# Out projection by pairs of row tiles, with the second norm, transposes and router logits moved between its matmuls

## The edit

The out projection goes through four pairs of row tiles, each pair through both blocks of columns. The weight chunks are therefore loaded and split four times (64 chunks instead of 16), each for two row tiles (6 matmuls). From the chunk with index 3 on, DVE makes the low part of every odd chunk and POOL that of every even one. The norm, the transposes, the copy and the logits of a pair stand in the engines' lists among the work of the next pair, as do the stores of its rows; only the last pair's come after the matmuls. The router's weights are padded from 20 to 32 columns; the eight matmuls of a pair's logits write four groups of 32 rows of PSUM, two matmuls to a group, and a small matmul with a selection matrix adds the four groups and transposes the result. The bias is padded too and is added to the first group alone.

```diff
+    c[:, K_SEL:K_END] = np.arange(NG + NE)[None, :] == p % 32
...
-        blocks += [(f"wo{b}", "M", [cols(w["w_out"], b * BANK, BANK)]) for b in range(2)]
+        OUT = [(p, c) for p in range(NT // 2) for c in range(2)]
+        blocks += [(f"wo{p}{c}", "M", [cols(w["w_out"], c * BANK, BANK)]) for p, c in OUT]
...
+        def dve_splits(c):
+            return c >= first_out + NH - 1 and chunks[c][1] % 2 == 1
+        def wait_lo(eng, c):
+            if dve_splits(c):
+                eng.wait_ge(lo_dve_ready, sum(dve_splits(n) for n in range(c + 1)))
+            else:
+                eng.wait_ge(lo_ready, sum(not dve_splits(n) for n in range(c + 1)))
...
+        for p, c in OUT:
+            for s in range(2):
+                bk.use(("wo", p, c, s), 2 * c + s)
         for t in range(NT):
...
+            bk.use(("n2T", t), 4, 2)
+        for p in range(NT // 2):
+            bk.use(("rt", p), 6)
+        bk.use(("lgt",), 7)
...
-                    sp.wait_ge(lo_ready, c - NR + 1)
+                    wait_lo(sp, c - NR)
...
+            def store_rows(t):
+                bk.wait_read(sp, ("wo", t // 2, 1, t % 2))
                 sp.dma_start(h_dram[t * P:(t + 1) * P, :], h_sb[:, t, :]).then_inc(h_stored, 16)
                 sp.wait_ge(n2_done, t + 1)
                 sp.dma_start(n2_dram[t * P:(t + 1) * P, :], xres[:, t, :]).then_inc(n2_stored, 16)
+            for j, (p, c) in enumerate(OUT):
+                for k in range(KT):
+                    load_chunk(first_out + j * KT + k)
+                    if j == 0 and k == 4:
+                        sp.wait_ge(mix_lo, 16)
+                    if j == 0 and k >= 4:
+                        for t in range(2 * k - 8, 2 * k - 6):
+                            sp.dma_start(xres[:, t, :], w["x"][t * P:(t + 1) * P, :]).then_inc(xres_in[t], 16)
+                    if p and c == 1 and k == 4:
+                        store_rows(2 * p - 2)
+                        store_rows(2 * p - 1)
+                if j == 0:
+                    sp.dma_start(g2b[:], w["norm2_g"].partition_broadcast(P)).then_inc(rt_in, 16)
+                    sp.dma_start(w_rt[:], w["w_rt"].rearrange("(k p) n -> p k n", p=P)).then_inc(rt_in, 16)
+                    sp.dma_start(b_rt[:], w["b_rt"].unsqueeze(1)).then_inc(rt_in, 16)
+            store_rows(NT - 2)
+            store_rows(NT - 1)
...
+            def turn_rows2(t):
+                name = ("n2T", t)
                 pe.wait_ge(n2_done, t + 1)
-                bk.wait_free(pe, ("n2T", t))
+                bk.wait_free(pe, name)
                 for k in range(KT):
...
+                    last = tr(ps[:, bk.col(name) + k * P:bk.col(name) + (k + 1) * P], xres[:, t, k * P:(k + 1) * P], ident)
+                bk.filled(last, name)
+            def logits(p):
+                name = ("rt", p)
+                bk.wait_free(pe, name)
+                for t in range(2 * p, 2 * p + 2):
+                    bk.wait_read(pe, ("n2T", t))
+                for k in range(KT):
+                    g = slice(k % 4 * 32, k % 4 * 32 + 32)
+                    last = mm(bank(name, 2 * P)[g, :], w_rt[:, k, :], n2T[p % 2][:, :, k * P:(k + 1) * P], start=k < 4, stop=k >= 4)
+                bk.filled(last, name)
+            def turn_logits(p):
+                bk.wait_read(pe, ("rt", p))
+                if p == 0:
+                    bk.wait_free(pe, ("lgt",))
+                for t in range(2 * p, 2 * p + 2):
+                    last = mm(bank(("lgt",))[:, t * (NG + NE):(t + 1) * (NG + NE)], lgT[:, t * P:(t + 1) * P], cst[:, K_SEL:K_END],
+                              start=t == 0, stop=t == NT - 1, skip_group_check=True)
+                return last
+            def rows_out_gemm(j, p, c):
+                for k in range(KT):
+                    n = first_out + j * KT + k
+                    wait_lo(pe, n)
+                    if j == 0:
+                        pe.wait_ge(mix_lo, 2 * (k + 1))
+                    for s in range(2):
+                        name = ("wo", p, c, s)
+                        if k == 0:
+                            bk.wait_free(pe, name)
+                        t = slice((2 * p + s) * P, (2 * p + s + 1) * P)
+                        last = three(bank(name), (n_hi[:, k, t], n_lo[:, k, t]), (w_hi[n % NH][:], w_lo[n % NH][:]), k == 0, k == KT - 1)
+                        if k == KT - 1:
+                            bk.filled(last, name)
+                        elif s == 1:
+                            last.then_inc(chunk_used, 1)
+                    if p and c == 0 and k == 4:
+                        if p == 1:
+                            pe.wait_ge(rt_in, 48)
+                        turn_rows2(2 * p - 2)
+                    if p and c == 0 and k == 6:
+                        turn_rows2(2 * p - 1)
+                    if p and c == 1 and k == 2:
+                        logits(p - 1)
+            for j, (p, c) in enumerate(OUT):
+                rows_out_gemm(j, p, c)
+            for p in range(NT // 2 - 1):
+                turn_logits(p)
+            turn_rows2(NT - 2)
+            turn_rows2(NT - 1)
+            logits(NT // 2 - 1)
+            bk.filled(turn_logits(NT // 2 - 1), ("lgt",))
...
+            def square_first(t):
+                bk.wait_read(act, ("wo", t // 2, 0, t % 2))
                 A(n2sq[:, 0:BANK], h_sb[:, t, 0:BANK], ACT.Square, accum_out=small[:, 280 + t:281 + t]).then_inc(h_half_sq, 1)
                 act.wait_ge(h_half_sq, t + 1)
-            for t in range(NT):
-                bk.wait_read(act, ("wo1", t))
+            def square_second(t):
+                bk.wait_read(act, ("wo", t // 2, 1, t % 2))
                 A(n2sq[:, BANK:], h_sb[:, t, BANK:], ACT.Square, accum_out=small[:, 296 + t:297 + t]).then_inc(h_sq, 1)
                 act.wait_ge(h_sq, t + 1)
...
+            def keep_n2T(t):
+                name = ("n2T", t)
                 bk.wait_full(act, name)
-                bk.read(A(lgT[:, g * BANK:(g + 1) * BANK], bank(name)[0:NG + NE, :], ACT.Identity, bias=b_rt[:]), name)
+                bk.read(nc.scalar.copy(n2T[t // 2 % 2][:, t % 2, :], ps[:, bk.col(name):bk.col(name) + D]), name)
+            def keep_logits(p):
+                name = ("rt", p)
+                bk.wait_full(act, name)
+                bk.read(A(lgT[:, 2 * p * P:(2 * p + 2) * P], bank(name, 2 * P), ACT.Identity, bias=b_rt[:]), name)
+            for j, (p, c) in enumerate(OUT):
+                for k in range(KT):
+                    hi(first_out + j * KT + k + NH - 1)
+                    if c == 1 and k in (1, 2):
+                        square_first(2 * p + k - 1)
+                    if p and c == 0 and k in (0, 1):
+                        square_second(2 * p - 2 + k)
+                    if p and c == 0 and k == 6:
+                        keep_n2T(2 * p - 2)
+                    if p and c == 1 and k == 0:
+                        keep_n2T(2 * p - 1)
+                    if p and c == 1 and k == 6:
+                        keep_logits(p - 1)
+            for t in (NT - 2, NT - 1):
+                square_second(t)
+            for t in (NT - 2, NT - 1):
+                keep_n2T(t)
+            keep_logits(NT // 2 - 1)
...
-            for bi in range(2):
-                for t in range(NT):
-                    name = (f"wo{bi}", t)
+            def add_rows_of(p, c):
+                for s in range(2):
+                    name, t, cs = ("wo", p, c, s), 2 * p + s, slice(c * BANK, (c + 1) * BANK)
                     bk.wait_full(dve, name)
-                    cs = slice(bi * BANK, (bi + 1) * BANK)
-                    if bi == 0:
+                    if c == 0:
                         dve.wait_ge(xres_in[t], 16)
                     bk.read(V.tensor_tensor(h_sb[:, t, cs], xres[:, t, cs], bank(name), ALU.add), name)
-                    if bi == 1 and t >= 3:
-                        if t == 3:
+            def lo(c):
+                if c < len(chunks) and dve_splits(c):
+                    dve.wait_ge(hi_ready, c + 1)
+                    V.tensor_tensor(w_lo[c % NH][:], w_raw[c % NR][:], w_hi[c % NH][:].bitcast(F32), ALU.subtract).then_inc(lo_dve_ready, 1)
+            for j, (p, c) in enumerate(OUT):
+                for k in range(KT):
+                    if j and k == 0:
+                        add_rows_of(*OUT[j - 1])
+                    lo(first_out + j * KT + k + NH - 1)
+                    if p and c == 0 and k in (3, 5):
+                        t = 2 * p - 2 + (k == 5)
+                        if t == 0:
                             dve.wait_ge(rt_in, 48)
...
+                        bk.wait_read(dve, ("wo", t // 2, 1, t % 2))
+                        norm2(t)
+            add_rows_of(*OUT[-1])
+            for t in (NT - 2, NT - 1):
+                bk.wait_read(dve, ("wo", t // 2, 1, t % 2))
                 norm2(t)
...
-                if c >= len(chunks):
+                if c >= len(chunks) or dve_splits(c):
...
+            def rstd2(t):
```

(76 more changed lines are left out.)

## The computation

```python
y_att = att.reshape(B, S, ATT_Q_W) @ w_att_branch[l]
y_ret = (jax.nn.silu(r_gate) * ret.reshape(B, S, RET_V_W)) @ w_ret_branch[l]
mixed = jax.nn.sigmoid(g_att) * y_att + jax.nn.sigmoid(g_ret) * y_ret
h = h + mixed @ w_out[l]                      # out projection, 1024 x 1024
n2 = rms_norm(h, norm2_g[l])
g_logits = n2 @ w_group + b_group             # 4 columns
e_logits = n2 @ w_er + b_er                   # 16 columns
# top group, top two of its experts, then SwiGLU experts on the rows of n2
h = h + hierarchical_moe(n2, ...)
```

## Baseline

| | us |
|---|---|
| median of 3 runs (lowest, highest) | 1695.18 (1694.76, 1698.31) |
| span of the profiled execution | 1696.8 |
| PE busy in it | 1513.2 (89%) |
| DVE, ACT, POOL busy | 1002.7, 701.3, 619.9 |
| share of the chain that ended last: PE, DVE, DMA, ACT | 72%, 8%, 7%, 4% |

### Its profile

How to read it: one execution, slowest core, us unless ns; L and a number is a source line. 1 busy time by engine, 2 the same in 40 slices (tenths; PEclk the granted TensorE clock), 3 DMA queues, 4 the chain that set the end, 5 groups by cost and what they waited for, 6 DMA issues and landing times.

```text
span 1696.8 us, 20193 instructions
## 1 busy us (share of the span) xinstructions
PE 1513.2 (89%) x7262; PEld 1240.6 (73%) x7262; DVE 1002.7 (59%) x1466; ACT 701.3 (41%) x1144; POOL 619.9 (37%) x429
## 2 busy tenths in 40 slices
PE   6989999998998979999999999999965988888870
PEld 6877898876987855776888788888724777777760
DVE  3249999999995677661000033372146777777764
ACT  5247212544235356762222233331224656666630
POOL 2310223344232341001222233222214888878844
PEclk9999999998999979999999999999976999999995
DMA  5200221131211122102112144434137776947478
GB/s 184 59 19 1 50 47 42 32 106 44 69 44 32 50 75 75 51 13 72 47 50 75 59 138 144 148 101 179 54 149 251 251 266 228 347 145 233 159 249 297
DMA packets 83486, 196.50 MB, mean 116 GB/s; under 512 B 10574, under 2 KB 32334, under 8 KB 81102
## 3 DMA queue, kind: packets, MB, share of 16 engines
q1 hardware_dynamic: 68430, 146.67, 26.7%
q0 software_dynamic: 11232, 40.90, 6.8%
q10 hardware_dynamic: 3744, 7.87, 1.2%
HBM read 198.55 MB, written 40.89 MB: 141 GB/s over the span
## 4 chain that ended last, share of the span: by engine, by line
PE 72%; DVE 8%; DMA 7%; issue 5%; ACT 4%; POOL 3%; ACTq 0%; POOLq 0%; SPq 0%; DVEq 0%
PE ps L649 20%; PE ps L650 20%; PE ps L651 20%; DMA e_x<-n_dram,rows_now 5%; PE ps L848 3%; DVE dist L1357 2%; PE ps L838 2%; POOL e_lo L1848 2%; PE ps L904 1%; DMA t_y<-y_dram,slot 1%; PE ps L865 1%; PE ps L777 1%; ACT e_hi L1259 1%; ACT junk L1079 1%; DMA xin<-in_x 1%
## 5 line engine op out<-in xcount | busy, mean ns | idle before, releaser
L1696 POOL TENSOR_TENSOR w_lo<-w_raw,w_hi 128x512 fp32r<-128x512 f32 (+1 forms) x160 | 216.8, 1358 | 696.1 <-ACT w_hi L969 695.5
L969 ACT CAST w_hi<-w_raw 128x512 fp32r<-128x512 f32 (+1 forms) x160 | 97.4, 614 | 500.4 <-PE ps L651 465.4
L649 PE MATMUL ps<-w_hi,n_hi 128*128 128x512 f32 (+2 forms) x704 | 244.9, 348 | 8.7 <-POOL w_lo L1696 6.8
L650 PE MATMUL ps<-w_lo,n_hi 128*128 128x512 f32 (+2 forms) x704 | 243.1, 345 | 0.0
L651 PE MATMUL ps<-w_hi,n_lo 128*128 128x512 f32 (+2 forms) x704 | 243.1, 345 | 0.0
L1470 DVE TENSOR_TENSOR a_lo<-a_raw,a_hi 128x1024 fp32r<-128x1024 f32 x32 | 40.1, 1255 | 291.1 <-ACT a_hi L1210 290.9
L1259 ACT CAST e_hi<-e_raw 128x2048 fp32r<-128x2048 f32 x93 | 174.6, 1912 | 85.1 <-PE ps L651 69.2
L1624 DVE TENSOR_TENSOR e_lo<-e_raw,e_hi 128x2048 fp32r<-128x2048 f32 x62 | 174.7, 2820 | 25.9 <-ACT e_hi L1259 25.8
L1394 DVE MAX8 small<-dist 128x8 f32<-128x384 f32 (+5 forms) x192 | 171.8, 895 | 6.6
L649 PE MATMUL ps<-n_hi,w_hi 128*128 128x512 f32 x448 | 175.6, 392 | 0.0
L650 PE MATMUL ps<-n_lo,w_hi 128*128 128x512 f32 x448 | 174.7, 390 | 0.0
(11 more groups left out here) (247 smaller groups left out, 2886.3 us busy)
## 6 DMA issues: line engine op xcount, KB each, us to landing
e_raw<-in_w_gate SPq DMA_DIRECT2D x62, 512.0 KB
e_raw<-in_w_up SPq DMA_DIRECT2D x62, 512.0 KB
e_raw<-in_w_down SPq DMA_DIRECT2D x31, 1024.0 KB
w_raw<-in_w_in SPq DMA_DIRECT2D x72, 256.0 KB, 2.7
y_dram<-e_y POOLq DMA_DIRECT2D x31, 512.0 KB, 5.6
a_raw<-att_dram SPq DMA_DIRECT2D x16, 512.0 KB, 3.5
a_raw<-ret_dram SPq DMA_DIRECT2D x16, 512.0 KB, 3.4
w_raw<-in_w_in SPq DMA_DIRECT2D x40, 128.0 KB, 2.4
```

The lines of the kernel that those rows point to most:

```text
L649: mm(out, a[0], b[0], start=first, stop=False, skip_group_check=skip)
L650: mm(out, a[0], b[1], start=False, stop=False, skip_group_check=skip)
L969: nc.scalar.copy(w_hi[c % NH][:, :width], w_raw[c % NR][:, :width]).then_inc(hi_ready, 1)
L1696: G.tensor_tensor(w_lo[c % NH][:, :width], w_raw[c % NR][:, :width], w_hi[c % NH][:, :width].bitcast(F32), ALU.subtract).then_inc(lo_ready, 1)
```

## Timing with the edit

The edit cost 1.6% of the run time.

| | before | after |
|---|---|---|
| median, us | 1695.20 | 1723.52 |
| lowest and highest, us | 1694.76, 1698.31 | 1719.94, 1725.75 |
| ratio to before (95% interval) | | 1.0158 (1.0137 to 1.0179) |
| profiled execution: its time, its span, us | 1698.31, 1696.8 | 1719.94, 1718.1 |
| first matmul of the projection to its last, us | 87.2 | 130.5 |

The page after, in 40 slices of 43.0 us; slices 27 to 30 (1117 to 1289 us) hold the changed part.

The account below looks back on a forecast made before the run. The prediction took PE to bound the projection, and a chain of norm, transposes, copies and logits matmuls, not PE throughput, to bound the tail. Its terms, -20 + 8 + 20 + 6 = +14 us, gave 1709 us, range 1700 to 1720.

Parts of the forecast that it names:

- tail, 34.1 us before: After the projection's last matmul: only the last pair's chain of norms, transposes, copies and logits remains, about 14 us, removing 20 us.
- transposes and logits between the matmuls: In the projection: the other pairs' transposes, six times 1 us, and logits, three times about 0.7 us, add 8 us.
- first block waits for its chunks: First pair's start: chunks held by the mix, then by residual rows, gain and router's weights in the queue; PE loses 20 us.
- clock after gaps, hand-over, stores: In the projection: a slower clock after gaps, waits at each chunk and row stores between loads add some 6 us.

## Afterwards

### Why the prediction had the direction and missed the size

The main cause of the slowdown: with pairs of row tiles PE uses a weight chunk in 1.36 us instead of 5.44, and the chunks don't come that fast. At the start they are held by the mix (the steps of DVE and ACT that make the projection's left operand) and by the residual rows in the same queue, later by the stores of rows. The projection now has eight blocks, each one pair of row tiles through one half of the columns: eight chunks, 48 matmuls, 10.9 us at PE's rate. The first block took 31.3 us, 20.4 more, and the stores cost 9.6 us in the later ones. The shorter tail (from the last matmul of the projection to the logits' copy), 21.4 us less, doesn't pay for this and for the work that now stands between the matmuls.

The forecast was 1709 us, 14 us more than before, with a range of 1700 to 1720. Its terms beside what the traces have:

| term | predicted | trace |
|---|---|---|
| tail, 34.1 us before | -20 | -21.4 (12.7 us) |
| transposes and logits between the matmuls | +8 | +10.9 |
| first block waits for its chunks | +20 | +20.4 (31.3 us for 10.9) |
| clock after gaps, hand-over, stores | +6 | +12.0 |
| sum | +14 | +21.9; span +21.3 |

- That the tail would shrink to about 14 us, estimated as 5 us of norms, 5 of transposes and copies and 4 of logits and their way back, held: the three parts took 3.5, 5.6 and 3.7 us.
- That the first block would lose 20 us because its chunks queue behind the mix and the residual rows held, size and reason. The fourth chunk was cast at 1150.8 us, behind the mix, and the ninth at 1169.4, behind the residual rows, the norm's gain and the router's weights. With six of the eight residual tiles and the router's weights, gain and bias loaded elsewhere the first two blocks took 35.4 us instead of 44.4; with the weights, gain and bias alone loaded earlier, 40.4, which bears out the 2 us that the forecast gave them in the first block (29.4 us instead of 31.3). How much the mix holds by itself was not measured alone: with the casts and loads ahead of it the first block took 19.8 us, but that edit also slowed the mix.
- The step that failed is the last term of the sum, "a slower clock after the gaps, the waits at each chunk and the stores of rows between loads add some 6 us". It was 12.0 us: 9.75 us in the six later blocks, and 2.2 us in the second block, which ran at a granted clock of 0.83 after the gaps (13.1 us instead of 10.9). The stores were mis-sized: they alone cost more than the whole term. In each of the three later pairs 2 MB of stores stand between the fifth and sixth chunk of the second block; ACT then waited 4.0 to 4.9 us for a chunk, and the second blocks of the pairs took 14.0, 16.5 and 14.7 us. With all stores after the last chunk they took 12.15 to 12.30, the six blocks 76.4 us instead of 86.0, and the kernel 1712.3 us instead of 1723.5.
- The transposes and logits between the matmuls were put at 8 us, 3 too few: 10.9 us. Transposes of a pair cost 2.4 us with the waits for the bank that both tiles share (0.4 us a pair), not twice 1 us, and a pair's logits 1.25 us, not 0.7.
- The waits at each chunk, which the same 6 us were to cover, cost nothing that shows: with the residual rows and the router's weights moved away, the second block had its chunks in time and its 48 matmuls took 10.90 us, as long as in the old order. So it is not the short chunk that costs but its supply.
- The traces differ by 21.3 us, the medians by 28.3 (25.3 on another chip). Most of these 7 us come from which executions were traced: that of the kernel before was the slowest of its four, 3.1 us above the median, and that of the kernel after the quickest of its four, 3.6 us below. A second trace of the changed kernel, 4.3 us below its own median, had the same changed part within 0.2 us. Where the slower executions spend their time stays open; no trace holds them. By the traced terms alone the kernel would have come to 1717 us, 8 us above the forecast; the rest of the miss is in this open part.

The Trainium skill, "DMA: Bandwidth & Descriptors", section "Queues, rings and completion order", says that on each DMA engine descriptors are consumed in ring order. The trace agrees: the sixth to eighth chunk were cast 3.1 to 3.3 us apart with 1 MB of residual rows between each two, and 0.8 to 0.9 us apart where those rows were moved away.

What the pairs could give: with casts and loads of the first chunks ahead of the mix and all stores after the last chunk, every block from the third on took 13.3 or 12.1 to 12.3 us (transposes or logits included), and the kernel 1708.6 us. Its first two blocks took 38.3 us for 21.8 us of work. An estimate from that trace: from the projection's first matmul to the logits' copy it took 128.3 us; without those 16.5 us that would be 111.8, 9.5 below the old kernel's 121.3. No run got there.

### What to carry to other kernels

Before a loop order is turned so that weights are streamed again and used in smaller portions, divide the time that the consumer takes per chunk by the same factor, and lay the new times of need against the times at which chunks came in the old trace, casts and other transfers of the same queue included. A long portion hides late arrivals that a short one lays bare. Whatever is moved under the matmuls brings its stores and loads along: count their megabytes as delay of the next chunk.

### What the runs showed of the hardware

- DVE and POOL slowed each other when both worked on two operands in SBUF. A 128x512 subtraction or addition of DVE took 0.68 us alone and 1.77 us beside a split on POOL; three of the splits took 5.10 us together, 1.7 us each instead of 1.3. In the kernel with the early casts POOL's splits ran beside the mix, which so ended 6.5 us later. The Trainium skill, "SBUF — State Buffer", section "SBUF: two separate sides", says that a DVE operation with two inputs in SBUF and a GpSimd operation that reads SBUF take a shared pair of ports under an exclusive lock, so that the one which comes second blocks until the first is done. The trace agrees: 1.77 us is DVE's own 0.68 and 1.09 us more, most of one split of 1.3 us.
- The issue of a transfer can hold the queue's engine. The bias, 128 rows of 4 bytes issued behind residual rows, gain and router's weights, kept SP for 5.62 us, and the ninth chunk was issued only after it. With the same three loads moved ahead of the projection, where no residual rows stood before them, its issue took 0.58 us.
- With their outputs in four groups of 32 rows of PSUM the logits matmuls overlapped. The trace has each float32 matmul as two passes: the 16 passes of a pair's logits, 256 columns each, took 1.07 us at full clock, 0.07 us each. In the kernel before, with one group, 20 passes of 512 columns took 8.70 us, 0.22 us per 256 columns; by an estimate from that, 16 would take 3.5 us. No run has the pairs with one group, so the share of the four groups is not measured alone.
